# RWKV-7 chunks and decode tokens of a hybrid decoder step in one phase: 64x64 block inverses, substitution for the rest, decode heads in four partition groups

### Which function is being tuned?

```python
def rwkv7_scan(S0, r, w, k, v, a, b):
    def step(S, inp):
        rt, wt, kt, vt, at, bt = inp
        sa = jnp.einsum('bhij,bhj->bhi', S, at)
        S = S * wt[:, :, None, :] + sa[..., None] * bt[:, :, None, :] + vt[..., None] * kt[:, :, None, :]
        return S, jnp.einsum('bhij,bhj->bhi', S, rt)
    xs = tuple(jnp.moveaxis(t, 1, 0) for t in (r, w, k, v, a, b))
    S, y = lax.scan(step, S0, xs)
    return S, jnp.moveaxis(y, 0, 1)

def rwkv7_mix(u, shift, S0, mu, ...):
    ...                                    # r, k, v, a, g, decay, kk by projections
    S, y = rwkv7_scan(S0.astype(jnp.float32), rh, decay, kh, vh, -kk, kk * hd(a))
    ...                                    # group norm of y, bonus term
    return (y.astype(u.dtype) * g) @ w_o, u[:, -1], S
```

### What does the change do?

- The three turns with nine phases become one phase. POOL, idle in the scan before, gets a list of its own in it.
- The inverse is taken of the two 64x64 diagonal blocks of each head only (`NLV` = 6 levels, `diag`). Block 0 of a head lies on partitions 0 to 63 and block 1 on 64 to 127, so the two products of a head use the two opposite corners of the PE array. Of `X` and `XT` one is now made by products and the other by a transpose (`turn_x`). The lower left 64x64 block (`low`) is used by substitution: `u_top`, `w_low`, `u_low` in place of one product with the full inverse.
- Between the steps of the inversion stand "pieces" (`piece(c, pos)`): in chunk 0 the masked products of the chunk (`late`) and the decode matrices (`d_turn`, `d_pair`, `d_mt`, `d_m2`, `d_prod`), in chunk 1 the outputs and the state of chunk 0 and the masked products of chunk 1.
- The masks by level (`Lm`) are multiplied by POOL instead of DVE, which also expands `V` and `U` of decode by sequence and scales the decode state. 41 small POOL copies in the preparation phase build the masks for it.
- Decode: head h lies on partitions 32*(h//4) on, column h%4, so four heads are on four partition groups. Its 32x32 inverse is written as (I + M^T)(M^2) + I + M. The state products go over all sequences and heads (`d_w`, `d_y`, `d_state`).
- The decode state `S0` lives in the ring. So the loads of the two slabs for the MLP (`first + 8`, `first + 9`) move from the projection phase to the end of the new phase, behind the eight stores of `wkv_s`.

The names in the rows of order: `seq` is `X`, `XT`, `T1`, `Lm`; `pool` is `G` or `G3`, `diag`, `low`; `ring` is `ch.ring`.

The diff, cut to its core:

```diff
@@ projection phase, SP
                 refill_quarters(ch, sp, first, 6, s["split"])
-                refill(ch, sp, first + 6, 1, s["done"], 4, 24)
-                refill(ch, sp, first + 7, 1, s["done"], 24, 28)
                 sp.wait_ge(s["stored"], 16)
@@ preparation phase, new list of POOL
+                for f in range(2):
+                    rr = slice(f * H64, (f + 1) * H64)
+                    for lv in range(LEVELS - 1):
+                        step(gp.tensor_copy(lvl64[rr, lv, :], ch.c(f"lvl{lv}")[rr, rr]))
+                    step(gp.tensor_copy(eye64[rr], ch.c("ident")[rr, rr]))
+                ...
@@ the scan: one phase
-        for c in range(3):
-            ...
+            def _(sp):
+                sp.dma_start(S0, dram["wkv_s0"]).then_inc(s["loaded"], 16)
+                ...
+                        sp.dma_start(dram["wkv_s"][:, m:m + 1], S0[:, m:m + 1]).then_inc(s["stored"], 16)
+                load_slab(ch, sp, first + 8)
+                sp.wait_ge(s["stored"], 16 * KT)
+                load_slab(ch, sp, first + 9)
+                ...
+                def late(c, k):
+                    for h in late_heads(c, k):
+                        ...
+                        pe.matmul(bank[:, 0:CH], a[pp, m, tok[c]], ar[pp, m, 1, tok[c]], start=True, stop=True, skip_group_check=True)
+                        pe.matmul(bank[:, CH:3 * CH], k_[pp, m, tok[c]], ar[pp, m, :, tok[c]], start=True, stop=True, skip_group_check=True).then_inc(s["late"], 1)
+                def t1(c, f, lv):
+                    ...
+                    for j in range(8):
+                        for rr in rows2:
+                            mm = pe.matmul(ch.bank[2 * f][rr, j * H64:(j + 1) * H64], Lm[f][rr, j, :], X[f][rr, j, :], start=True, stop=True)
+                    mm.then_inc(s["t1"], 1)
+                ...
+                def invert(c):
+                    for f in range(2):
+                        turn_x(c, f, 0)
+                    for lv in range(1, NLV):
+                        for f in range(2):
+                            t1(c, f, lv)
+                        piece(c, 3 * lv - 3)
+                        for f in range(2 if lv > 1 else 0):
+                            turn_x(c, f, lv - 1)
+                        piece(c, 3 * lv - 2)
+                        for f in range(2):
+                            dx(c, f, lv)
+                        piece(c, 3 * lv - 1)
+                ...
+                early(0)
+                invert(0)
+                early(1)
+                for n in range(4, 6):
+                    ...
+                    turn(n, n)
+                invert(1)
+                ...
+                for n in range(6, 10):
+                    turn(n, n - 2)
+                d_w()
+                ...
+                w_product(1)
+                d_u()
+                u_top(1)
+                d_y()
+                w_low(1)
+                u_low(1)
+                d_state(0)
+                outputs(1)
+                state(1)
+                d_state(1)
+            ...
+            def _(pool_):
+                    ...
+                    pool_.tensor_tensor(Lm[f], diag[c][:, 8 * f:8 * f + 8, :], lvl64[:, lv, :].unsqueeze(1).broadcast_to((P, 8, H64)), ALU.mult).then_inc(s["lm"], 1)
+            ...
+            def _(dve):
+                ...
+                step(dve.memset(diag[0], 0.0))
+                step(dve.tensor_tensor(ecm[:, :].unsqueeze(2), ec[:, :, 0:1], em[:, :, 1:2], ALU.mult))
+                early(0)
+                step(dve.memset(G3, 0.0))
+                invert(0)
+                ...
```

More of the change, by code:

```diff
@@ L1287, in rwkv_mixer @@
         mcol, em, ec = sb("mcol", [P, KT, NCH]), sb("em", [P, KT, NCH]), sb("ec", [P, KT, len(SEGS)])
-        omka = sb("omka", [P, KT])
+        omka, ecm = sb("omka", [P, KT]), sb("ecm", [P, KT])
+        lvl64, mask3 = sb("lvl64", [P, LEVELS - 1, H64]), sb("mask3", [P, 3 * CH])
+        at = KT * N - 384
+        masks = u[:, :, :].rearrange("p k n -> p (k n)")
+        mask4, eye4, eye64, batch4 = masks[:, at:at + P], masks[:, at + P:at + P + NS], masks[:, at + 160:at + 224], masks[:, at + 224:at + 232]
         kk_, cum = xx, x1
-        with Phase(nc, "dve squared summed ssum logged rooted cums exp1 exp2 exp3 used") as s:
+        with Phase(nc, "dve built squared summed ssum logged rooted cums exp1 exp2 exp3 used") as s:
             @s["block"].scalar
@@ L1305, in _ @@
                 act.activation(x2[:, :, :], cum[:, :, :], ACT.Exp).then_inc(s["exp3"], 1)
+            @s["block"].gpsimd
+            def _(gp):
+                step = Steps(gp, s["built"])
+                for f in range(2):
[3 more added lines that the diff above has]
+                    step(gp.tensor_copy(eye64[rr], ch.c("ident")[rr, rr]))
+                for g in range(P // NS):
+                    rr = slice(g * NS, (g + 1) * NS)
+                    for x in range(4):
+                        step(gp.tensor_copy(mask4[rr, x * NS:(x + 1) * NS], ch.c("incl4" if x % 2 else "strict4", NS)[:, 0:NS]))
+                    step(gp.tensor_copy(eye4[rr], ch.c("ident")[rr, rr]))
+                    step(gp.tensor_copy(batch4[rr], ch.c("batch", NS)))
+                for x, name in enumerate(("incl", "strict", "incl")):
+                    step(gp.tensor_copy(mask3[:, x * CH:(x + 1) * CH], ch.c(name)))
             @s["block"].tensor
@@ new lines, in rwkv_mixer @@
+        seq = sb("seq", [P, 2, 4, 8, H64])
+        X, XT, T1, Lm = ([seq[:, f, j, :, :] for f in range(2)] for j in range(4))
+        yT, k_ = w, k
+        flat, uflat = pool, u[:, :, :].rearrange("p k n -> p (k n)")
+        G3 = cut(flat, 0, NH, 3, CH)
+        diag = [cut(flat, 6 * D + c * D, NH, H64) for c in range(NCH)]
+        low = [cut(flat, 8 * D, NH, H64), cut(uflat, 0, NH, H64)]
+        S0 = ch.ring[:, (first + 7) % 2, :].rearrange("p (m b i) -> p m b i", m=KT, b=DB)
+        other = ch.ring[:, (first + 6) % 2, :]
@@ new lines, in rwkv_mixer @@
+        arm = cut(other, 0, KT, SEQ + NS)
+        gd = cut(other, KT * (SEQ + NS), 4, 4, NS)
+        tokd = cut(other, KT * (SEQ + NS) + 16 * NS, 3, 4 * HD)
+        Wd, Ud = cut(uflat, D, 4 * HD), cut(uflat, D + 4 * HD, 4 * HD)
+        MT, IMT, M2 = (cut(uflat, D + 8 * HD + j * P, 4, NS) for j in range(3))
+        vexp, uexp = (seq[:, f, :, :, :].rearrange("p a b d -> p (a b d)").rearrange("p (j b d) -> p j b d", j=4, b=DB) for f in range(2))
+        POS = 15
+        NLV = 6
+        head = lambda h: (h // 2, h % 2, slice(HD * (h % 2), HD * (h % 2) + HD))
@@ new lines, in rwkv_mixer @@
+        small = lambda h: (h // 4, h % 4, slice(NS * (h // 4), NS * (h // 4) + NS))
+        hc = lambda h: slice(h * HD, (h + 1) * HD)
+        rows2 = (slice(0, H64), slice(H64, P))
+        par = lambda x, q: x.rearrange("p (m two d) -> p two m d", two=2, d=HD)[:, q, :, :]
+        tok = [slice(c * CH, (c + 1) * CH) for c in range(NCH)]
+        dec = slice(SEQ, N)
+        lvx = lambda c, f, lv: 2 * NLV * c + 2 * lv + f + 1
+        prod = lambda c, f, lv: 2 * (NLV - 1) * c + 2 * (lv - 1) + f + 1
```

698 lines of the change are left out of this document (451 added, 247 removed).

### What does the profiler show before the change?

The page is one execution under the profiler, slowest core; times in us unless marked ns, Lnnn a source line. Parts: engine busy times, 40 slices in busy tenths (PEclk is TensorE's granted clock), DMA queues, the critical chain, the costliest instruction groups (busy, mean ns, idle before and its releaser), DMA issues. The chain is left out here.

```text
span 2968.9 us, 43382 instructions
## 1 busy us (share of the span) xinstructions
PE 2539.7 (86%) x16934; PEld 2260.0 (76%) x16934; DVE 1548.9 (52%) x2426; ACT 1017.7 (34%) x1830; POOL 221.4 (7%) x176
## 2 busy tenths in 40 slices
PE   6999779997974878787999785679997999788999
PEld 6887449997943877436999775559997987557999
DVE  3352545655547553467656455346655342554655
ACT  3221345533431111004543541134434320344533
POOL 0000112010000000002001013002010000112011
PEclk9798889998986987558999896669998899789999
DMA  5525645553420000003554320125553524744552
GB/s 189 172 82 188 215 139 193 164 165 93 133 68 1 1 1 1 32 29 116 166 164 155 120 92 1 64 95 186 162 165 108 178 81 138 266 146 165 165 164 95
DMA packets 111264, 360.57 MB, mean 121 GB/s; under 512 B 13028, under 2 KB 14948, under 8 KB 108132
## 3 DMA queue, kind: packets, MB, share of 16 engines
q1 hardware_dynamic: 108772, 353.79, 36.9%
q10 hardware_dynamic: 2304, 4.20, 0.4%
HBM read 345.97 MB, written 28.61 MB: 126 GB/s over the span
## 5 line engine op out<-in xcount | busy, mean ns | idle before, releaser
L611 DVE TENSOR_TENSOR parts<-ring,parts 128x1024 fp32r<-128x1024 f32 x320 | 407.1, 1274 | 334.1 <-ACT parts L539 334.1
L539 ACT ACTIVATE parts<-ring 128x1024 fp32r<-128x1024 f32 x320 | 338.6, 1060 | 519.4 <-PE bank L492 499.6
L490 PE MATMUL bank<-hidden_high,parts 128*128 128x288 f32 x1280 | 380.5, 297 | 0.0
L490 PE MATMUL bank<-uh,parts 128*128 128x288 f32 x1280 | 379.7, 297 | 0.0
L491 PE MATMUL bank<-ul,parts 128*128 128x288 f32 x1280 | 377.6, 295 | 0.0
L491 PE MATMUL bank<-hidden_low,parts 128*128 128x288 f32 x1280 | 377.6, 295 | 0.0
L492 PE MATMUL bank<-hidden_high,parts 128*128 128x288 f32 x1280 | 376.4, 294 | 0.0
L492 PE MATMUL bank<-uh,parts 128*128 128x288 f32 x1280 | 376.3, 294 | 0.0
L492 PEld LDWEIGHTS bank<-uh,parts 128*128 128x128 f32 x1280 | 241.1, 188 | 0.0
L492 PEld LDWEIGHTS bank<-hidden_high,parts 128*128 128x128 f32 x1280 | 241.1, 188 | 0.0
L491 PEld LDWEIGHTS bank<-hidden_low,parts 128*128 128x128 f32 x1280 | 240.3, 188 | 0.4
(11 more groups left out here) (470 smaller groups left out, 4338.2 us busy)
## 6 DMA issues: line engine op xcount, KB each, us to landing
ring<-in_wts SPq DMA_DIRECT2D x430, 512.0 KB, 4.7
raw<-in_cmp SPq DMA_DIRECT2D x112, 256.0 KB, 3.0
raw<-in_slc SPq DMA_DIRECT2D x96, 256.0 KB, 3.9
out_win_out<-in_win SPq DMA_DIRECT2D x16, 1016.0 KB
ring<-in_w SPq DMA_DIRECT2D x16, 512.0 KB, 4.5
raw<-in_winT SPq DMA_DIRECT2D x8, 1024.0 KB, 7.2
ring<-in_winT SPq DMA_DIRECT2D x8, 1024.0 KB, 7.9
ring<-in_slc SPq DMA_DIRECT2D x32, 256.0 KB, 4.0
```

What stands on the lines that cost most here:

```text
L490: pe.matmul(out, wh, src_h(k), start=(start and k == 0), stop=False)
L539: act.activation(parts[:, t % NHIGH, 0, :], quarter(t), ACT.Copy).then_inc(s["high_made"], 1)
L611: dve.tensor_tensor(parts[:, t % NHIGH, 1, :], quarter(t), parts[:, t % NHIGH, 0, :].bitcast(F32), ALU.subtract).then_inc(s["split"], 1)
```

### How fast was the old version?

| | |
|---|---|
| median of three runs | 2967.1 us |
| the profiled execution | 2970.94 us, span 2968.9 us |
| PE busy in the span | 86%, mean granted clock 0.874 |
| DVE, ACT, POOL busy | 52%, 34%, 7% |
| the three turns of the scan loop | 922.4 to 1330.9 us of the span |
| their PE busy time | 331.9 us of 408.5 us |
| group norm phase | 1330.9 to 1365.4 us |

### What was expected?

PE was taken to bound the kernel, its clock deciding nearly each term. Scan stages of 13.5 + 60 + 8 + 60 + 90 = 231.5 us replace 408.5, less 1: gain 176 us, forecast 2791 us, range 2750 to 2890.

### Did it help?

Change in run time: -7.4%.

| | before | after |
|---|---|---|
| median | 2967.7 us (4 runs) | 2750.9 us (4 runs, 2745.4 to 2752.2) |
| profiled execution, span | 2970.9, 2968.9 us | 2745.4, 2743.6 us |
| mean granted clock | 0.874 | 0.895 |
| first product of the scan to first of the group norm | 407.9 us | 191.5 us |

The ratio of the medians is 0.926, with a 95% interval of 0.925 to 0.928, which from 2967.1 us gives 2748.7 us. The change makes the kernel 217 us faster; forecast were 176 us and 2791 us. The direction was right.

The account below looks back on a forecast made before the run.

Parts of the forecast that it names:

- the price of the pairs: Inversions: 64x64 products in opposite corners run together at 0.056 us each at full clock, 0.113 without a partner.
- The two rivals with half clock: Half clock all through: 2910 us, chance 0.17; slower than before, corner products one at a time: 3024 us, chance 0.06.
- the tail, 90 us: Chunk 1's outputs and decode, after the inversions: 72 us at full clock, 122 at half, 90 taken.
- `d_state` 32 with 512 columns: Decode state products in the tail: 0.48 us each at full clock, 15.4 us; four abreast 0.21 each.
- The end: End of the tail: DVE's last adds, POOL's scaling and one store, 8.5 us.
- chunk 0: Inversion of chunk 0 with its pieces: 60 us in place of 81.5, of which 51.4 products.
- the 48 small products: Small products among the pieces of chunk 0's inversion: up to 0.113 us each, 5.4 us.
- chunk 1, 55.6 for 60: Inversion of chunk 1 with chunk 0's outputs: 60 us, of which 48.4 products, 6 for DVE and 5 for waits.
- the 12 copies of `early`: Start of the phase: DVE's 8 masked copies and 4 copies of 64x256 at 0.43 us each, 5.2 us.
- the clearing: Start of the phase: `memset(G3)`, 6144 columns on DVE, 5.2 us, ahead of `first_x` and so on the path.
- the 8 us between: Between the two inversions: `early(1)` with its copies, one POOL multiplication and `first_x` follow one another, 8 us.
- the ring loads: Six loads (3 MB) behind the stores cost nothing, covered by the group norm phase; up to 29 us without that cover.

Follow-up runs that it names:

- corners apart: Changed kernel with the inversions' 64x64 products ordered eight of the upper partitions, then eight of the lower, instead of alternating; 2836.0 us.
- Pieces after: Changed kernel with the pieces that stood between the inversion levels moved behind each inversion, in the same order; 2769.9 us.
- clear later: Changed kernel with VectorE's clearing of the 128x6144 buffer put behind the two additions that start chunk 0's inversion; 2749.5 us.
- loads later: Kernel before the change, its two slab loads issued at the start of the scan's first phase instead of the projection phase's end; 2966.0 us.
- two and two: Changed kernel with the inversions' 64x64 products ordered two heads in the upper corner, then two in the lower; one run, 2755.8 us.
- outputs by tokens: Changed kernel with the decode outputs' 128 products of 4 columns replaced by 32-column weights with the state moving, plus 16 turning products; ratio to before 0.924.
- groups in turn: Changed kernel with decode turning and state products ordered so those of one partition group follow each other; 2752.8 us.
- four and four: Changed kernel with the inversions' 64x64 products ordered four heads in the upper corner, then four in the lower; one run, 2769.0 us.

### Why was the prediction right in direction and missed the time?

**The mechanism held.** The phase became PE's alone, the clock stayed near 1.00 in the inversions (0.97 and 0.94), and the price of the pairs was nearly right: 0.063 measured, 0.056 put in. With eight and eight it would have been 0.104; put in without partners was 0.113, and the trace has 0.117 for a corner alone. The two rivals with half clock did not come; how they would have looked is the middle stretch of "corners apart".

**The step that failed is the tail, 90 us, and in it `d_state` 32 with 512 columns.** I priced it by products in turn, 0.48 each, 15.4 us; they ran eight abreast, 0.123 each at full clock: 3.9 us, and 5.6 as the clock was. I read the row that I priced from wrongly: the records of L1533 start two at a time at first, so 0.48 was already the price with one partner. The prediction had four abreast only as a variant, at 0.21. The 24 transposes, put in at 5.8 us, took 2.9. `d_w` with its 16 others is 4.2 us of work and 2.4 of gap in place of 8.1, its 128 products 0.023 each, and waits are 1.2 us in place of 6. At full clock the tail would have been about 55 instead of 72. For half clock I had added 18 us; it was on for 27 us and took about 11, an estimate (the rows in it at the price of such rows at 1.00; `d_y` itself has no row there), as `d_y` (13.3 us, put in with its 32 others at 9.0 for full clock) and the products behind fell into it. The end, 10.8 us for 8.5, went the other way.

**The same fault, smaller, in chunk 0**, 46.0 for 60. `d_turn` 1.5 for 6.2 (four groups of columns together), the 48 small products 2.5 for 5.4 (three times 0.82), the 16 transposes 2.1 for 3.9, and 7.5 of the 9 us for bubbles and a slow start: PE idles 0.16 us and loses 1.3 at the lower clock (5.3 us from 929.66 to 934.97 for two groups of 2.02). "Pieces after" shows why: with nothing to fill them the levels have no gaps, for the other eight heads cover the copies. The pairs went the other way, 30.3 us for 26.9.

Behind `d_turn` and the transposes stands one misreading. A float32 product is two MATMUL records, as the text ahead of the prediction says, but a `transpose` is one: L1394 has 24 records for 24 transposes in chunk 0, L1466 of the changed kernel 48 for 48. So x8 in the row of L1394 was eight transposes, 0.13 each at half clock, where I had read four; in the changed kernel eight take 1.03 us, 0.13 each, not 0.243.

In chunk 1, 55.6 for 60, the pairs cost 3 us more than put in, and PE idles 2.3 us where 11 were put in for waits.

**What was right by its terms**: the 12 copies of `early` (0.440 and 0.42 for 0.43), the clearing (5.18 for 5.2, on the path, as "clear later" shows), the 8 us between, the group norm at 34.5 us and the MLP without a wait for the ring. `Lm` takes 1.3 us on POOL instead of 1.04, hidden as said, but for 1.16 us of DVE's time at the start of chunk 1. The 41 POOL copies cost nothing: from 858.60 to 913.93 the preparation takes 55.3 us, as in "loads later" (863.29 to 918.63).

**What the forecast did not have**: the ring loads gave 2.4 us by leaving the projection phase. I looked only at where they went, not at what their issue had held up.

The range reached to 2755 by two of these mis-sizings and stopped at 2750. The unknown small products, the pairs apart, had been taken from the nearest row with fewer partners than the new code gives, so their errors had one sign and added up. That the total still came to the edge of the range is luck in part: the tail's gaps and its end were longer than put in, and the pairs dearer.

### What carries over to other kernels?

Price a small product by how many tiles of the array its neighbours in program order leave free: corners that alternate cost 0.063 us against 0.104 with eight and eight, four groups of columns 0.063 against 0.17. It need not be strictly in turn: two and two cost 0.064. Runs of one corner also ran at a lower clock here, which cost as much again. Where a row of the trace shows such a product alone, it is an upper bound, and several upper bounds added up are no likeliest value. Count the records of a kind of product before you price it: a transpose had one where a product had two. With weights of 64x64 and few moving columns, exchange the operands if the other form has narrower weights: 13.3 us became 4.6.

### What was not expected of the hardware?

- Two corners write one PSUM bank side by side, at 0.063 us a product where a corner alone takes 0.117.
- 128 products with 64x32 weights take 3.0 us, 0.023 each, but PE waits 1.6 to 2.4 us in their midst for nothing that the profile shows, in each execution looked at, and in both places where "outputs by tokens" has them. The traces speak for the supply of instructions: in all 15 such stalls of the twelve profiles a DMA of the queue that the page calls instruction starts within 0.6 us of the last record before the stall, and PE goes on 2.2 to 2.7 us behind that start. No run was made to test it.
- The granted clock of the tail has two courses over the same instructions: a mean of 0.74 to 0.76 in four of the profiled executions (the changed kernel, "groups in turn", "clear later", "four and four"), 0.62 to 0.63 in three ("corners apart", "pieces after", "two and two"), and the tail is 9 to 10 us longer in these.
- Products do not start in program order. A tile of the array seems to hold one record that runs and three that wait, and those behind go past. State products of 32x64 weights, four records to a tile, keep their time when they are ordered by group; turning products, twelve to a group, do not.
